# Split fp32r products replaced by plain fp32 products in two blocks' dense layers

## The edit

The products of block 1's projections (but for the value projection, which was plain already) and of the feed-forward net become one fp32 matmul each. The splits of weights and activations on ScalarE, VectorE and GpSimd go, with their buffers. All weights go through four slots from beginning to end. The product of the gated values is written to `Y` in place of a buffer that was split. What waited for a split now waits for the load, the norm's output, or the last use of the weights. The core of the diff:

```diff
-        FIRST4, LAST4 = 9, 22
         def place_of(n):
-            return n % (4 if FIRST4 <= n < LAST4 else 2)
+            return n % 4
...
-        def multiply(e, n, b, jobs, wh, wl, low, used, H, Lo, k0, k1, ks, N, ready=None):
-            _, hi, lo = pieces(n, jobs, wh, wl)
-            e.wait_ge(*low[n])
+        def multiply(e, n, b, jobs, used, X, k0, k1, ks, N, ready=None):
+            c, _, j, _ = jobs[n]
+            if n == 0 or jobs[n - 1][0] != c:
+                e.wait_ge(*landed[c])
             for k in range(k0, k1):
-                for x, (W, X) in enumerate(((hi, H), (lo, H), (hi, Lo))):
-                    if ready and x != 1:
-                        e.wait_ge(*ready(k, x))
-                    m = e.matmul(b[:, 0:N], W[:, k - k0, :], X[:, k, :], start=(k == 0 and x == 0),
-                                 stop=(k == ks - 1 and x == 2))
+                if ready:
+                    e.wait_ge(*ready(k))
+                m = e.matmul(b[:, 0:N], slot(c)[:, k - k0, 128 * j:128 * j + 128], X[:, k, :], start=(k == 0),
+                             stop=(k == ks - 1))
             m.then_inc(*used.by(n))
...
             # ScalarE, start of block 1
-            split1(0)
             for k in R8:
                 e.wait_ge(l_x[k // 2], 16)
                 squares(n1, k, SQ, XT[:, k, :])
             inverse_root(e, n1, "n1", T, RS[:, 0:T], D)
-            for k in R8:
-                e.wait_ge(*n1.out[k])
-                copy(XH1[:, k, :], HT[:, k, :], xh.by(k))
-            split1(1)
-            split1(2)
...
             # ScalarE, start of the feed-forward net
-            split2(0)
             for k in R8:
                 e.wait_ge(*h1_s[k % 2][k])
                 squares(n5, k, SQ5, H1[:, k, :])
             inverse_root(e, n5, "n5", L, RS4, D)
-            for k in R8:
-                e.wait_ge(*n5.out[k])
-                copy(UH[:, k, :], U3[:, k, :], uh.by(k))
-            split2(1)
-            split2(2)
...
             # SyncE, weight loads
-                if n in (10, 11):
-                    e.wait_ge(*w_used[31])
```

More of the change, by code:

```diff
@@ L10 @@
 F32 = mybir.dt.float32
-F32R = mybir.dt.float32r
 U32 = mybir.dt.uint32
@@ L127, in build @@
         LOW = 25300
[L128 to L139, removed]
+        arena = sb("arena", [P, LOW])
+        high = sb("high", [P, 12288])
         ps = [ctx.enter_context(nc.psum_tensor(f"ps{i}", [P, 512], F32)) for i in range(8)]
@@ L239, in build @@
         P3s += [bi.rearrange("p (h i) t -> p i h t", i=2)[:, i, :, :] for i in HALVES]
+        Y = arena[:, 0:22 * L].rearrange("p (k t) -> p k t", k=22)
+        left = arena[:, 12000:16884]
         H1, U3 = eight(bias[:, 0:8 * L]), eight(bias[:, 8 * L:16 * L])
@@ L244, in build @@
         CV2 = [left[:, 1096 + L * i:1096 + L * i + L] for i in range(4)]
-        YT = [left[:, 2184 + L * i:2184 + L * i + L] for i in HALVES]
         RS4 = left[:, 4612:4884]
@@ L311, in build @@
         n1, n2, nj0, nj1, n4, n5, n6 = (Norm(n) for n in ("n1", "n2", "nj0", "nj1", "n4", "n5", "n6"))
-        xh, mh = steps("xh", list(R8)), steps("mh", list(R8))
-        xl = [steps("xl_even", (0, 2, 4, 6)), steps("xl_odd", (1, 3, 5, 7))]
-        ml = [steps("ml_even", (0, 2, 4, 6)), steps("ml_odd", (1, 3, 5, 7))]
         lower = steps("lower", ["mx", "d0", "d1", "sum", "inv", "lb", "omlb"])
@@ L318, in build @@
         jobs1 = [(c, 8, j, j == 3) for c in (0, 1, 3, 4, 5, 6, 7, 8) for j in R4]
-        w_hi, w_lo, w_used = (steps(n, list(range(32))) for n in ("w_hi", "w_lo", "w_used"))
+        w_used = steps("w_used", list(range(32)))
         q_a = steps("q_act", [(x, j) for j in R4 for x in ("e", "q")] + ["ln", "exp"])
@@ L409, in build @@
         h1_s = [steps("h1_even", (0, 2, 4, 6)), steps("h1_odd", (1, 3, 5, 7))]
-        uh = steps("uh", list(R8))
-        ul = [steps("ul_even", (0, 2, 4, 6)), steps("ul_odd", (1, 3, 5, 7))]
         pad0 = steps("pad0", [(q, x) for q in R4 for x in HALVES])
         jobs2 = [(8, (0, 2, 1, 3))] * 11 + [(8, (0, 1, 2, 3)), (8, (0, 1, 2, 3)), (6, (0, 1, 2, 3))] * 2
-        jobs2 = [(LAST4 + c, nk, j, x == 3) for c, (nk, js) in enumerate(jobs2) for x, j in enumerate(js)]
+        jobs2 = [(22 + c, nk, j, x == 3) for c, (nk, js) in enumerate(jobs2) for x, j in enumerate(js)]
         NJ = len(jobs2)
-        f_hi, f_lo, f_used = (steps(n, list(range(NJ))) for n in ("f_hi", "f_lo", "f_used"))
+        f_used = steps("f_used", list(range(NJ)))
         TG = [(k, g) for k in range(22) for g in HALVES]
@@ L419, in build @@
         ff_v = steps("ff_dve", [(k, g, x) for k, g in TG for x in (1, 2)])
[L420 to L423, removed]
+        y_a = steps("y_act", list(range(22)))
+        y_v = steps("y_dve", list(range(22)))
         z_a = steps("z_act", [(k, x) for k in R8 for x in ("c", "sq")])
@@ L638, in fresh @@
             return bank[name]
-        freed = {0: w_lo[3], 1: w_lo[7], 2: v_t[1], 3: w_lo[11], 4: w_lo[15], 5: w_lo[19], 6: w_lo[23], 7: w_lo[27],
-                 8: w_lo[31], 17: lin_t["z"], 18: lin_t["gv", 3], 19: lin_t["gs", 3], 20: wo_t[3], 21: wo_t[7]}
+        freed = {0: w_used[3], 1: w_used[7], 2: v_t[1], 3: w_used[11], 4: w_used[15], 5: w_used[19], 6: w_used[23],
+                 7: w_used[27], 8: w_used[31], 17: lin_t["z"], 18: lin_t["gv", 3], 19: lin_t["gs", 3], 20: wo_t[3], 21: wo_t[7]}
         for c in R4:
@@ L646, in build @@
             if last:
-                freed[c] = f_lo[n]
+                freed[c] = f_used[n]
         def row(u, n):
@@ L658, in row_used @@
             return (pay_t if n % 2 else acc_v)[16 * u + (n - 32) // 2]
[L660 to L681, removed]
-        def multiply(e, n, b, jobs, wh, wl, low, used, H, Lo, k0, k1, ks, N, ready=None):
-            _, hi, lo = pieces(n, jobs, wh, wl)
-            e.wait_ge(*low[n])
-            for k in range(k0, k1):
-                for x, (W, X) in enumerate(((hi, H), (lo, H), (hi, Lo))):
-                    if ready and x != 1:
-                        e.wait_ge(*ready(k, x))
-                    m = e.matmul(b[:, 0:N], W[:, k - k0, :], X[:, k, :], start=(k == 0 and x == 0),
-                                 stop=(k == ks - 1 and x == 2))
+        def multiply(e, n, b, jobs, used, X, k0, k1, ks, N, ready=None):
+            c, _, j, _ = jobs[n]
+            if n == 0 or jobs[n - 1][0] != c:
+                e.wait_ge(*landed[c])
+            for k in range(k0, k1):
+                if ready:
+                    e.wait_ge(*ready(k))
+                m = e.matmul(b[:, 0:N], slot(c)[:, k - k0, 128 * j:128 * j + 128], X[:, k, :], start=(k == 0),
+                             stop=(k == ks - 1))
             m.then_inc(*used.by(n))
@@ L759, in _, with tile1 @@
             square_sums(e, n1, "n1", T, SQ)
-            def tile1(t, name, ready=None):
-                multiply(e, t, fresh(e, name), jobs1, WH1, WL1, w_lo, w_used, XH1, XL1, 0, 8, 8, T, ready)
+            def tile1(t, name, X, ready=None):
+                multiply(e, t, fresh(e, name), jobs1, w_used, X, 0, 8, 8, T, ready)
             for j in R4:
-                tile1(j, ("q", j), None if j else lambda k, x: xl[k % 2][k] if x else xh[k])
+                tile1(j, ("q", j), HT, None if j else lambda k: n1.out[k])
             for j in R4:
-                tile1(4 + j, ("f", j))
+                tile1(4 + j, ("f", j), HT)
             e.wait_ge(*landed[2])
@@ L774, in _ @@
             for j in R4:
-                tile1(8 + j, ("g", j))
+                tile1(8 + j, ("g", j), HT)
             def conv_norm(j):
@@ L784, in conv @@
                     for j in R4:
-                        tile1(12 + 4 * x + j, (name, j))
+                        tile1(12 + 4 * x + j, (name, j), HT)
                         if x == 2 and j:
@@ L845, in _ @@
             for k in R8:
-                tile1(24 + k, ("x1", k), None if k else lambda k, x: ml[k % 2][k] if x else mh[k])
+                tile1(24 + k, ("x1", k), MIX, None if k else lambda k: cn_v[k] if k < 4 else hg_out[k - 4])
             square_sums(e, n2, "n2", T, SQ)
@@ L1076, in _ @@
             square_sums(e, n5, "n5", L, SQ5)
-            def tile2(n, b, H, Lo, k0, k1, ks, ready=None):
-                multiply(e, n, b, jobs2, WH2, WL2, f_lo, f_used, H, Lo, k0, k1, ks, L, ready)
             for t, (k, g) in enumerate(TG):
-                tile2(t, fresh(e, ("ff", k, g)), UH, UL, 0, 8, 8, None if t else lambda k, x: ul[k % 2][k] if x else uh[k])
+                multiply(e, t, fresh(e, ("ff", k, g)), jobs2, f_used, U3, 0, 8, 8, L, None if t else lambda k: n5.out[k])
             sums = fresh(e, "n6")
@@ L1089, in _ @@
                         b = fresh(e, ("z", z)) if c == 0 else bank["z", z]
-                        tile2(t, b, YH, YL, k0, k1, 22, (lambda k, x: y_v["l", k] if x else y_a["h", k]) if not half and not j else None)
+                        multiply(e, t, b, jobs2, f_used, Y, k0, k1, 22, L, None if half or j else lambda k: y_v[k])
                         t += 1
```

(99 more changed lines are left out.)

## The computation

```python
# block 1
h = rmsnorm(x, norm_mix)
c_gate, hc, b_gate, q, f_pre, v, g = split(h @ w_in)      # 1024 -> 3584
mix = concat(short_conv_mixer(c_gate, hc, b_gate), hgrn2_mixer(q, f_pre, v, g))
x = x + mix @ w_out                                       # 1024 -> 1024
x = rmsnorm(x + peer_ffn(rmsnorm(x, norm_ffn)), norm_f)   # top-k rows of two 16384 x 1024 tables
# block 2, on 16 + 256 tokens
h = concat(meta_tokens, x)
h = h + rmsnorm(concat(attention(u), gla(u)) @ w_o, ...)  # u = rmsnorm(h) @ w_in
a = rmsnorm(h) @ w_ffn_in                                 # 1024 -> 2 * 2816
a = conv3_along_tokens(a) + conv_b
val, gate = a[..., :2816], a[..., 2816:]
h = h + rmsnorm((gelu(gate) * val) @ w_ffn_out)           # 2816 -> 1024
```

## Where the time went without the edit

| | before |
|---|---|
| median of 3 runs | 1449.15 us (1449.01 to 1453.81) |
| profiled execution, span | 1440.55 us, span 1438.5 us |
| TensorE matmul busy | 958.7 us (67%) |
| VectorE busy | 927.9 us (65%) |
| ScalarE busy | 371.1 us (26%) |
| GpSimd busy | 632.4 us (44%) |
| mean granted clock of TensorE | 0.827 |
| chain that ended last | PE 40%, POOL 25%, DVE 14%, issue 9%, DMA 9%, ACT 2% |

### Its profile

The page is one execution under the profiler, slowest core; times in us unless marked ns, Lnnn a source line. Parts: engine busy times, 40 slices in busy tenths (PEclk is TensorE's granted clock), DMA queues, the critical chain, the costliest instruction groups (busy, mean ns, idle before and its releaser), DMA issues.

```text
span 1438.5 us, 13633 instructions
## 1 busy us (share of the span) xinstructions
PE 958.7 (67%) x4844; PEld 710.8 (49%) x4844; DVE 927.9 (65%) x1773; ACT 371.1 (26%) x769; POOL 632.4 (44%) x591
## 2 busy tenths in 40 slices
PE   5997898350632605466726053177999996999997
PEld 4797887120211202162502011026767774999996
DVE  3547347778968789788687896742263114788733
ACT  4544221110100101112011011011233124777632
POOL 2015007777777777776777777770001002000000
PEclk8999899695775957878969588598985587999998
DMA  4473449999999999999999999990600011555440
GB/s 167 156 202 125 174 174 401 365 365 376 347 369 369 355 375 360 338 334 337 352 372 352 373 356 365 360 362 23 226 1 0 1 59 59 176 176 176 162 162 30
DMA packets 137043, 353.59 MB, mean 246 GB/s; under 512 B 19952, under 2 KB 43664, under 8 KB 136848
## 3 DMA queue, kind: packets, MB, share of 16 engines
q0 software_dynamic: 73728, 268.47, 50.3%
q1 hardware_dynamic: 62000, 84.02, 17.4%
q10 hardware_dynamic: 1248, 0.23, 0.1%
HBM read 351.64 MB, written 1.05 MB: 245 GB/s over the span
## 4 chain that ended last, share of the span: by engine, by line
PE 40%; POOL 25%; DVE 14%; issue 9%; DMA 9%; ACT 2%; SPq 0%; DVEq 0%; POOLq 0%; ACTq 0%
PE ps L690 20%; POOL high L2096 15%; POOL arena L2096 10%; PE ps L696 8%; DVE arena L1805 3%; DMA arena<-in_v_tab,ids 3%; DMA high<-in_v_tab,ids 2%; PE ps L1045 2%; PE ps L908 2%; DMA high<-in_u_tab,ids 2%; PE ps L719 1%; PE ps L704 1%; DVE arena L714 1%; PE ps L994 1%; PE ps L772 1%
## 5 line engine op out<-in xcount | busy, mean ns | idle before, releaser
L908 PE MATMUL ps<-high,arena 128*128 128x512 f32 x292 | 155.7, 663 | 245.4 <-ACT arena L1111 201.3
L908 PEld LDWEIGHTS ps<-high,arena 128*128 128x128 f32 x292 | 55.4, 207 | 342.6 <-ACT arena L1111 228.1
L908 PE MATMUL ps<-arena 128*128 128x512 f32 x220 | 117.0, 660 | 145.9 <-DMA arena<-in_v_tab,ids 80.6
L1779 DVE CUSTOM_DVE_ANT_0 high<-high,arena 128x1024 f32<-128x1024 f32 x145 | 177.4, 1226 | 35.1 <-DMA high<-in_u_tab,ids 28.2
L2096 POOL DMA_INDIRECT high<-in_v_tab,ids x147 | 167.1, 1136 | 54.3 <-issue 43.1
L2096 POOL DMA_INDIRECT high<-in_u_tab,ids x145 | 167.0, 1152 | 48.0 <-issue 44.9
L681 DVE TENSOR_TENSOR wl<-ring,wh 128x1024 fp32r<-128x1024 f32 (+1 forms) x100 | 121.2, 1217 | 76.7 <-ACT wh L674 76.7
L2096 POOL DMA_INDIRECT arena<-in_u_tab,ids x111 | 119.8, 1080 | 101.1 <-DVE arena L1730 67.6
L1779 DVE CUSTOM_DVE_ANT_0 arena<-arena 128x1024 f32<-128x1024 f32 x111 | 135.7, 1225 | 34.8 <-DMA arena<-in_u_tab,ids 31.2
L908 PEld LDWEIGHTS ps<-arena 128*128 128x128 f32 x220 | 42.3, 208 | 219.4 <-ACT arena L1111 133.4
L2096 POOL DMA_INDIRECT arena<-in_v_tab,ids x109 | 126.0, 1156 | 40.2 <-issue 31.6
(11 more groups left out here) (259 smaller groups left out, 1958.6 us busy)
## 6 DMA issues: line engine op xcount, KB each, us to landing
ring<-in_w_ff SPq DMA_DIRECT2D x22, 1024.0 KB, 7.0
ring<-in_w_in SPq DMA_DIRECT2D x9, 2048.0 KB, 9.2
high<-in_w_in SPq DMA_DIRECT2D x4, 2048.0 KB, 13.4
ring<-in_w_ff SPq DMA_DIRECT2D x4, 2048.0 KB, 7.8
ring<-in_w_out SPq DMA_DIRECT2D x2, 2048.0 KB, 7.8
ring<-in_wq SPq DMA_DIRECT2D x2, 2048.0 KB, 13.4
high<-in_wq SPq DMA_DIRECT2D x2, 2048.0 KB, 13.1
ring<-in_w_o SPq DMA_DIRECT2D x2, 2048.0 KB, 8.9
```

The source lines that it names most:

```text
L908: m = e.matmul(pay[half][:, :], DG[d % 2], gbuf[r][:, 512 * half:512 * half + 512], start=(col == 1), stop=(col == 127))
L1779: e.tensor_tensor_reduce(gbuf[r], gbuf[r], H2N[i], 1.0, 0.0, ALU.mult, ALU.add, AA[i][:, col:col + 1]).then_inc(*dot.by(32 * u + n))
```

## Timing with the edit

New time over old: 1.0248, so slower.

The changed kernel takes 1485.88 us (median of 10 runs) against 1449.9 us for the kernel before (10 runs); the ratio is 1.0248, 95% interval 1.0214 to 1.0282. It is slower by about 36 us.

What follows compares the result with a forecast made beforehand. The prediction took TensorE to bound the kernel wherever split products run in a stream. Dearer tiles less exposed splits, 44 + 13 - 7 - 4 - 4 = +42 us, gave 1491 us, range 1479 to 1502.

Steps and rivals of the forecast that it cites:

- The price of the feed-forward net's tiles: Feed-forward net: 66 tiles' worth, each 0.54 to 0.73 us dearer as plain fp32, taken as +44 us.
- The splits ahead of the feed-forward net: Before the feed-forward net: a weight split delays the squares, further splits the second tile; removing them gives -4 us.
- Block 1's tiles: Block 1: 32 tiles, each about 0.4 us dearer as plain fp32 products, +13 us.
- Block 1's exposed splits: Block 1: removing splits that TensorE waits for gives -7 us at the start, -4 us at the recurrence's end.
- The splits under TensorE: The other some 200 us of splits on ScalarE and VectorE run under TensorE; removing them brings nothing.
- The retrieval stage only shifts: The retrieval stage, between block 1 and the feed-forward net, only shifts; no term in the sum.
- Four slots bring nothing: Weight loads: four slots bring nothing, as TensorE hardly waits for weights.

## Afterwards

### Why the forecast of a slower kernel was right, and where its terms were off

**The main cause: a plain fp32 product costs TensorE more than the three fp32r products it replaces, and TensorE alone sets the pace of the feed-forward net.** One plain product of 272 columns shows in the trace as two records of 229 ns (32.08 us over 140), 458 ns; three fp32r matmuls take 3 x 125 = 376 ns (26.35 us over 210, times three), both at the full granted clock. A tile (128 output features for all tokens, eight products) goes from 3.01 to 3.67 us, and 66 tiles' worth make +43 us at the steady rates. With the products made plain and every split left in place, the feed-forward net took 256.9 us against 217.4 us, +39.5 us, and the kernel 1507.89 us. With the change in the feed-forward net alone the ratio to before was 1.0242, with the whole change 1.0248; with the change in block 1 alone 0.9997.

The Trainium skill, page "FP8 and Floating Point Precision", section "TensorE Precision Notes", says that true fp32 goes through the array in four passes. The trace fits that: a plain product takes 1.68 ns a column (458 ns for 272 columns, 858 ns for the value projection's 512), which is four cycles of the 2.4 GHz clock, and an fp32r one 0.46 ns, 1.1 cycles.

**The price of the feed-forward net's tiles: right, a little high.** The forecast said +44 us, the steady rates make it +43 us and the experiment shows +39.5 us. The first tile runs while the splits still go on, so its higher price (0.7 us) doesn't show: from the norm's sums to the second tile it took 15.8 us in before and 15.6 us with plain products and all splits. The rest is a slow start of the kernel before that the forecast didn't count: behind its first tile TensorE ran at half the clock. Windows of TensorE in before (us, PE, granted clock, DMA share, GB/s):

```profile
1216.00:1220.00 4.00, 3.32 (x12) 0.50 0.00 0
1220.00:1224.00 4.00, 3.89 (x17) 0.50 0.14 24
1224.00:1228.00 4.00, 4.00 (x29) 0.85 1.05 354
1228.00:1232.00 4.00, 4.00 (x34) 1.00 0.47 151
```

with plain products and every split left in place, where the second tile starts at 1267.23 us:

```profile
1263.00:1267.00 4.00, 3.62 (x10) 0.70 0.00 0
1267.00:1271.00 4.00, 3.77 (x17) 1.00 0.12 10
```

and after, where the first tile starts at 1224.63 us:

```profile
1224.00:1228.00 4.00, 3.37 (x15) 1.00 0.01 2
1228.00:1232.00 4.00, 4.00 (x19) 1.00 0.00 0
```

In before the granted clock is 0.50 (the 1.2 GHz level) for 8 us, and 17 records fit into 4 us where 34 do later. With plain products it is 1.00 (2.4 GHz) when the stream of tiles starts, with the splits gone and with the splits kept. Before's 65 tiles after the first took 201.6 us; without the six pairs of matmuls for the next norm that stand between them (0.46 us a pair) that is 3.1 us more than at the steady 3.01 us a tile.

**The splits ahead of the feed-forward net: right.** They were taken at 4 us; with the product held plain, the stage takes 256.9 us with the splits and 253.0 us without, 3.9 us less. The weight split ahead of the squares (1.06 us in the chain of before) lies before the count begins, in a stage that scatters by 4 us, so whether its removal brought anything isn't shown.

**Block 1's tiles: mis-sized.** The forecast had +13 us for 32 tiles: 3.31 us for a plain tile less 2.99 us for a split one, 0.32 us, taken as about 0.4 us. Both prices came from short windows. The 29 plain records that were set against 6 us reach over 6.42 us in the trace, since records cut by the window's edges are counted whole; for the 120 split records it took the 14.96 us that a window of 20 us gives as busy, where the chain has 14.40 us. In the chain a plain tile of 16 records takes 3.46 us, or 3.48 us in the first long piece (27.86 us for 128), and a split tile 2.88 us, which is +0.58 us. The run with plain products and all splits shows +18.2 us for 32 tiles, 0.57 us each.

**Block 1's exposed splits: the places were right, the start was too small.** The forecast gave 7 us for the start and 4 us for the end of the recurrence; with the product held plain, the splits' removal is worth 17.3 us. By the two chains, 54.29 - 41.32 = 13.0 us of it lie ahead of the value projection, 3.1 us between there and the output projection, 1.2 us behind; the last two, 4.3 us, come near the 4 us forecast for the end of the recurrence. Of the 13.0 us, 7.3 us come from the squares no longer standing behind the split of the first weights (the sums of squares start at 6.36 us, not 13.61 us); with just the wait for the first weights put back ahead of the squares, block 1 ended 5.6 us later. Another 1.2 us is that those sums took 6.61 us with the splits and 5.40 us without, for a reason that isn't known. The remaining 4.5 us fit the ladder in which each slice of the normed input was copied, subtracted and followed by two more weight splits before the second tile; this is read from the chain and was not tried alone.

What the squares wait for now is in the chain of the kernel after:

```profile
4.39 0.53 POOL upz L1897
...
5.31 0.44 ACTq L1081
...
5.80 0.42 ACT arena L1069
```

On this chain it is no longer a load: ScalarE first waits for a constant that GpSimd fills, then issues two loads of its own.

**The splits under TensorE: right.** Some 200 us of them were said to bring nothing. In the feed-forward net VectorE's and ScalarE's work doubled when they were kept beside plain products (12.97 and 12.85 us busy in 20 us, against 6.43 and 6.36 us), and TensorE's rate stayed at 89 records in 20 us.

**The retrieval stage only shifts: right, though the two profiles seem to say otherwise.** It took 805.2 us in one and 816.0 us in the other. A kernel with block 1 untouched and only the feed-forward net changed also took 815.0 us there, and the kernel with block 1 changed alone, 823.4 us in its profiled execution, has the median of before. The growth is scatter of single executions: before's profiled execution lay 9.4 us under its kernel's median and after's 2.3 us over, and with that taken out the stage takes 814.5 us before and 813.8 us after. What drives the scatter wasn't tried.

**Four slots bring nothing: not tried alone, but nothing speaks against it.** They are part of both single changes. With two slots, plain products and all splits, no weight load behind the first stands on the chain of block 1 or of the feed-forward net.

**Terms against measurements:** the forecast was 1491 us, in a range of 1479 to 1502 us, and 1485.88 us was measured. 44 + 13 - 7 - 4 - 4 = +42 us was forecast; 39.5 + 18.2 - 17.3 - 3.9 = +36.5 us is what the traces give, and +36.0 us the medians. The two errors in block 1, +5 us and -6 us, cancel by luck; most of what is left of the miss is the slow start in the feed-forward net, 3.1 us.

### What to carry to other kernels

Before work is taken off two helper engines, see who sets the pace: here some 244 us less of ScalarE and VectorE bought about 21 us, all at the starts of stages and at the end of a recurrence where TensorE waited, and the dearer product cost about 58 us. Price a matmul by its time per tile in a long piece of the chain, not by the number of instructions or by counting records in a short window. The two halves of such a change can be had apart: block 1's half alone changes the time by a ratio of 0.9997, the feed-forward half alone by 1.0242, against 1.0248 for both.

### What the runs showed that was not expected

- The retrieval stage, mostly gathers and the work on them, took between 805.2 and 834.6 us in six profiled executions, more than many changes are worth; stage times of two profiles can't be subtracted there.
- In the kernel before TensorE ran at a granted clock of 0.50 for some 8 us where a stream of split products set in, at 1216 to 1224 us and likewise at 24 to 32 us in block 1. With plain products the clock was 1.00 by the second tile in both places, with the splits gone and with the splits kept, so the loss of the splits isn't what brought it up. What did wasn't tried.
- In the split stream the weight loads filled their path completely (20.00 of 20 us), in the plain stream 16.56 of 20 us; whether the fp32r matmuls are held to 125 ns by their loads was not tried.
